# The adaLN gate summed on VectorE through the head turns, an S5 loop with two weight places, and S5 rows ordered by selection products, in a hybrid DeltaNet and S5 block

**Profile.** The page is one execution under the profiler, slowest core; times in us unless marked ns, Lnnn a source line. Parts: engine busy times, 40 slices in busy tenths (PEclk is TensorE's granted clock), DMA queues, the critical chain, the costliest instruction groups (busy, mean ns, idle before and its releaser), DMA issues. The chain is left out here.

```text
span 736.1 us, 9848 instructions; the slowest of 8 cores (720.4 to 736.1 us)
## 1 busy us (share of the span) xinstructions
PE 642.5 (87%) x3430; PEld 477.3 (65%) x3430; DVE 478.1 (65%) x1346; ACT 261.9 (36%) x643; POOL 160.3 (22%) x127
## 2 busy tenths in 40 slices
PE   2858799599977898999999999999999999999965
PEld 2433699576643375877787877877778878475532
DVE  1689899766412111878787887878878788675122
ACT  3535410223221134534644456344453444312110
POOL 1022593072100102421303222132131210101000
PEclk9878788688769998989999999999999999999968
DMA  8846200012139335210100201002010000548470
GB/s 261 267 133 193 68 30 0 1 21 43 38 114 327 140 118 171 87 58 29 58 30 28 88 28 59 30 29 86 30 56 33 1 30 1 172 127 298 123 284 29
DMA packets 22753, 68.44 MB, mean 93 GB/s; under 512 B 7344, under 2 KB 8176, under 8 KB 21424
## 3 DMA queue, kind: packets, MB, share of 16 engines
q1 hardware_dynamic: 21040, 63.57, 26.6%
q10 hardware_dynamic: 1664, 4.24, 1.7%
HBM read 65.80 MB, written 0.82 MB: 91 GB/s over the span
## 5 line engine op out<-in xcount | busy, mean ns | idle before, releaser
L165 PE MATMUL ps<-hH,wH 128*128 128x512 f32 (+1 forms) x320 | 133.7, 418 | 5.2 <-POOL wL L160 3.5
L167 PE MATMUL ps<-hH,wL 128*128 128x512 f32 (+1 forms) x320 | 119.9, 375 | 0.0
L166 PE MATMUL ps<-hL,wH 128*128 128x512 f32 (+1 forms) x320 | 119.4, 373 | 0.0
L160 POOL TENSOR_TENSOR wL<-raw,wH 128x1024 fp32r<-128x1024 f32 x27 | 65.6, 2431 | 170.2 <-ACT wH L155 170.2
L165 PEld LDWEIGHTS ps<-hH,wH 128*128 128x128 f32 x320 | 61.6, 192 | 14.9 <-issue 4.9
L167 PEld LDWEIGHTS ps<-hH,wL 128*128 128x128 f32 x320 | 61.2, 191 | 11.1
L166 PEld LDWEIGHTS ps<-hL,wH 128*128 128x128 f32 x320 | 61.8, 193 | 4.4
L1570 ACT ACTIVATE xs<-ps,cols 128x128 f32<-128x128 f32 x56 | 20.6, 368 | 119.2 <-PE ps L1425 119.1
L1241 PE MATMUL ps<-raw,hO 128*128 128x512 f32 x76 | 38.3, 607 | 1.3 <-DMA raw<-in_w_dram 1.3
L1748 DVE SCALAR_TENSOR_TENSOR kc<-cin_k,cw,kc 128x1024 f32<-128x1024 f32 x24 | 30.8, 1282 | 12.9 <-ACT kc L1505 12.4
L635 PE MATMUL ps<-wada,p 128*128 128x512 f32 x64 | 34.4, 696 | 3.2 <-DMA wada<-in_wada_dram 3.2
(11 more groups left out here) (397 smaller groups left out, 1385.4 us busy)
## 6 DMA issues: line engine op xcount, KB each, us to landing
raw<-in_w_dram SPq DMA_DIRECT2D x67, 512.0 KB, 4.3
wada<-in_wada_dram SPq DMA_DIRECT2D x8, 1024.0 KB, 7.7
wada<-in_wada_dram SPq DMA_DIRECT2D x2, 2048.0 KB, 19.3
rg<-g_scratch SPq DMA_DIRECT2D x8, 512.0 KB, 3.7
xr<-in_x_dram ACTq DMA_DIRECT2D x5, 512.0 KB, 8.4
xr<-in_x_dram SPq DMA_DIRECT2D x3, 512.0 KB, 8.1
kc<-in_w_dram SPq DMA_DIRECT2D x2, 512.0 KB, 6.4
cst<-in_cst_dram SPq DMA_DIRECT2D x1, 512.0 KB, 9.1
```

Of the source, the lines that this page charges most:

```text
L160: ins = eng.tensor_tensor(lo, raw_of(t), hi.bitcast(F32), ALU.subtract)
L165: pe.matmul(dst, lh, rh, start=first, stop=False)
L166: pe.matmul(dst, lh, rl, start=False, stop=False)
L167: return pe.matmul(dst, ll, rh, start=False, stop=last)
```

**Timings so far.**

- three runs, us: 779.86, 733.95, 737.22 (median 737.22)
- profiled execution, us: 737.88
- its span on the slowest core (core 5), us: 736.1; the eight cores 720.4 to 736.1
- mean granted TensorE clock by core: 0.914 (core 5) to 0.954 (core 0)
- busy on core 5, us (share): PE 642.5 (87%), DVE 478.1 (65%), ACT 261.9 (36%), POOL 160.3 (22%)
- moved by DMA on core 5: 68.44 MB, 93 GB/s over the span

**Computes.**

```python
mod = c @ w_ada[layer] + b_ada[layer]
shift, scale, gate = jnp.split(mod, 3, axis=-1)
h = rmsnorm(x) * (1.0 + scale[:, None, :]) + shift[:, None, :]
proj = h @ w_in[layer]
qkv, z_a, beta_in, a_in, u_s5, z_b, gate_a, gate_b = jnp.split(proj, split_idx, axis=-1)
y_a = deltanet_branch(qkv, z_a, beta_in, a_in, ...)
y_b = s5_branch(u_s5, z_b, ...)
merged = jax.nn.sigmoid(gate_a) * y_a + jax.nn.sigmoid(gate_b) * y_b
x = x + gate[:, None, :] * (merged @ w_out[layer])
return rmsnorm(x) * final_norm_w
```

**Patch.**

**The gate** leaves the S5 output stage. Turn b + 1 has a `gate_rows(b)` on DVE, at slot 4: `gateB += wgate_rows[b] * c[b]`, 128 rows of the gate's weight times a value of c per partition, accumulated over eight turns. SP loads the 512 KB for each into `gtan`, which is free until the last turns. In the tail two products with ones sum over the partitions and give every row the sum; ACT scales it.

**Turn 0.** The four z tiles get places of their own in buffers of the first head (TILES_TURN0), and k, q and v of head 0 take the ring, loaded in the S5 output stage. ACT and POOL split v first; TensorE makes the Gram matrices after half of v's units; ACT does the keys before z.

**The S5 loop.** The tables are four products. The weights of pass 0 are DVE's (`first_weights`), of passes 1 to 3 POOL's alone, in two places in turn (`dgw` and `raw[:,1]`), started by the signal that ends the tables. The skip term becomes a product with the identity onto the taps in PSUM; DVE forms the terms. `chunk_states` has two pairs of banks in turn. `decay_and_beta` moves behind the loop, half of it ahead of the second swap and half behind it.

**y.** Instead of the way through DRAM, `y_rows` sets y's rows in order with 8 products per pass on a selection matrix `sel`, into a PSUM bank (YB) that stays up through the barrier. The stage behind reads that bank. There z's third tile stands behind the transposes of gelu(y) and its fourth behind the GLU.

```diff
+TILES_TURN0 = range(TILE_DN + 2, TILE_DN + 2 + OWN_TILES)
...
+RING = [t for t in range(NTILES) if not any(t in tiles for tiles in TILES_APART)]
...
-            return raw[:, t % RW, :]
+            return raw[:, RING.index(t) % RW, :]
...
+            dgw2 = [dgw, raw[:, 1, :].rearrange("p (g c) -> p g c", g=CG)]
...
+                    pool.wait_ge(s5tab, NDVE)
                     for i in range(1, CT):
+                        w = dgw2[i % 2]
+                        if i >= 2:
+                            pool.wait_ge(wT_full, i - 1)
+                        pool.tensor_tensor(v4(w), Bb(0, i), Av(ua, i), ALU.mult).then_inc(p_done, 1)
+                        pool.wait_ge(w_ready, 2 + i)
+                        pool.tensor_tensor(v4(wt2), Bb(1, i), Av(va, i), ALU.mult).then_inc(p_done, 1)
+                        pool.wait_ge(p_done, PSTEPS * OUT_POOL + 2 * i)
+                        pool.tensor_tensor(v4(w), v4(w), v4(wt2), ALU.add).then_inc(w_ready, 1)
...
+                        pe.wait_ge(skipped, i + 1)
+                        for n in range(2):
+                            mm = pe.matmul(ps[0:GI, 6 + n, :].rearrange("p (g c) -> p g c", g=4)[:, :, 0:GI], cst[0:GI, IDENT, 0:GI],
+                                           skips[i % 3][:, 4 * n:4 * n + 4, :], start=False, stop=True)
...
-                        decay_and_beta(i)
...
+                    for i in range(CT // 2, CT):
+                        decay_and_beta(i)
                     pe.wait_ge(ba_copied, 1)
...
+                    def y_rows(i):
+
+                        if i == 0:
+                            pe.wait_ge(J_copied, 1)
+                            pe.wait_ge(ba_in, 64)
+                        pe.wait_ge(yo_done, 2 * i + 2)
+                        for j in range(STEP):
+                            mm = pe.matmul(ps[:, YB, i * P:(i + 1) * P], sel[:, STEP - 1 - j:STEP - 1 - j + P], yo[i % NY][:, j, :, :].rearrange("c g i -> c (g i)"),
+                                           start=(j == 0), stop=(j == STEP - 1))
+                        mm.then_inc(y_turned, 1)
...
+                    for dst, src, mag, n in ((areR, ct, mgk, OC), (aimR, st_, mgk, OC), (are2R, ct2, mgk2, NB), (aim2R, st2, mgk2, NB)):
+                        m[0] += 1
+                        tt(dst[:, :, ::-1], src[:, :, 0:n], mag[:, :, :].rearrange("p k g -> p g k"), ALU.mult).then_inc(s5tab, 1)
...
-                    powers(0)
+                    first_weights()
+                    for i in range(3):
+                        skip_term(i)
...
-                    sp.dma_start(y4[:, :], y_dram).then_inc(y_in, 16)
...
+                    for n in "kqv":
+                        load_w(sp, tile_of_head(0, n))
...
+                    z_rows(2)
                     pe.wait_ge(turned_out, 1)
...
-                    gate(0, 5)
+                    z_rows(3)
                     pe.wait_ge(yg_done, 2)
...
-                    gate(5, 16)
                     pe.wait_ge(turned_out, 2)
...
+                    dve.memset(gateB[:, :], 0.0).then_inc(gate_zero, 1)
...
+            raw_more[TILES_TURN0] = [kc[1][:, :], kc[2][:, :], flat(Y[1]), flat(kn[1])]
...
+                    def load_gate(k):
+                        if k:
+                            sp.wait_ge(S["gate_acc"], k)
+                        sp.dma_start(gtan[:, 0:D], a["wgate"][k]).then_inc(S["gate_w"], 16)
...
-                            units(pe, t, 24, 32)
+                            units(pe, t, 24, 28)
                             gram(t)
-                            units(pe, t, 32, UNITS_HEAD)
+                            units(pe, t, 28, UNITS_HEAD)
...
+                            split_hi(act, tile_of_head(t, "v"))
                             evict(t, "k", 0)
...
+                        dve.scalar_tensor_tensor(gateB[:, :], gtan[:, 0:D], cG[:, k:k + 1], gateB[:, :], ALU.mult, ALU.add).then_inc(S["gate_acc"], 1)
...
+                            if b < HEADS and s == GATE_SLOT:
+                                gate_rows(b)
...
+                    for n in range(2):
+                        mm = pe.matmul(ps[:, 6 + n, :], cst[:, ONES, :], gateB[:, half(n)], start=True, stop=True)
...
+                    act.activation(gateB[:, :], both(6), ACT.Copy, scale=0.5).then_inc(Z["gate_out"], 1)
```

More of the change, by code:

```diff
@@ L24 @@
 CW = 512
+YB = 1
 SUB = 16
@@ L36 @@
 NCOL = 7
[L39 removed]
+TILE_U, TILE_ZB, TILE_PB = 0, 4, 10
+TILES_ZB, TILES_GLU = (4, 5, 6, 9), (7, 8)
 TILE_DN = 14
@@ L87, with build_program @@
 AX = mybir.AxisListType.X
-def build_program(nc, a, out, y_dram, g_dram):
+def build_program(nc, a, out, g_dram):
     ctx = ExitStack()
@@ L116, in raw_of @@
         def raw_of(t):
-            for tiles in (TILES_S5B, TILES_LAST, TILES_TAIL):
+            for tiles in TILES_APART:
                 if t in tiles:
                     return raw_more[tiles][t - tiles[0]]
-            return raw[:, t % RW, :]
+            return raw[:, RING.index(t) % RW, :]
         def wait_landed(eng, t):
@@ L139, in load_w @@
             before = [n for n in range(t) if n % RL == t % RL]
-            if not any(t in tiles for tiles in (TILES_S5B, TILES_LAST, TILES_TAIL)):
-                before += [n for n in range(t) if n % RW == t % RW and n not in TILES_S5B and n not in TILES_LAST]
+            if t in RING:
+                before += RING[RING.index(t) % RW:RING.index(t):RW]
             for n in sorted({max([n for n in before if (n in SPLIT) == split], default=-1) for split in (True, False)} - {-1}):
@@ L397, in build_program @@
             dg_in = [sem(f"dg_in{n}") for n in range(NK)]
-            y_stored = [sem(f"y_stored{n}") for n in range(NY)]
+            y_turned = sem("y_turned")
             g8 = lambda i: slice(i * CG, (i + 1) * CG)
@@ L404, in build_program @@
             Av = lambda t, i: t[:, :, g8(i)].rearrange("p k g -> p g k").unsqueeze(3).to_broadcast([P, CG, STEP, GI])
-            skip = q[0:GI, NN:NN + CG * GI // GROUPS, :].rearrange("p a g -> p (a g)").rearrange("p (g i) -> p g i", g=CG)
+            skips = [q[0:GI, n:n + CG * GI // GROUPS, :].rearrange("p a g -> p (a g)").rearrange("p (g i) -> p g i", g=CG) for n in (LR, NN, MAG)]
             NTAB = 68
@@ L449, in _ @@
                     sp.dma_start(baW, a["wba"]).then_inc(ba_in, 16)
+                    sp.dma_start(sel[:, :], a["sel"]).then_inc(ba_in, 16)
                     sp.dma_start(dtb, a["dtb"]).then_inc(ba_in, 16)
                     sp.dma_start(alog, a["alog"]).then_inc(ba_in, 16)
-                    for t in range(RW, TILE_LATE):
-                        load_w(sp, t)
+                    load_w(sp, RW)
                     for i in range(CT):
@@ L462, in _ @@
                         sp.wait_ge(dg_in[n], 16 * STEP * CT // NK)
[L463 to L469 removed]
+                    sp.wait_ge(wT_full, CT)
+                    for t in range(RW + 1, TILE_LATE + 1):
+                        load_w(sp, t)
                     sp.wait_ge(g_stored, 16)
@@ L714, in _ @@
                         chunk_states(i)
+                    pe.wait_ge(own_done, CT)
+                    pe.wait_ge(k_in, 16)
+                    pe.matmul(ps[:, 1, 0:GROUPS * (OC - 1)], cst[:, JSWAP, :], flat(XO), start=True, stop=True).then_inc(J_full, 1)
+                    for i in range(CT // 2):
                         decay_and_beta(i)
-                    pe.wait_ge(own_done, CT)
-                    pe.matmul(ps[:, 1, 0:GROUPS * (OC - 1)], cst[:, JSWAP, :], flat(XO), start=True, stop=True).then_inc(J_full, 1)
                     pe.wait_ge(pre_done, 4 * CT)
@@ L1003, in _ @@
                 def _(sp):
-                    sp.dma_start(y4[:, :], y_dram).then_inc(y_in, 16)
                     sp.dma_start(glub[:, :], a["glub"]).then_inc(gate_in, 16)
-                    for n, tiles in enumerate((range(TILES_S5B[0], TILE_PB), range(TILE_PB, TILE_DN))):
-                        for t in tiles:
-                            load_w(sp, t)
-                        sp.dma_start(wada[:, n, :, :], a["wada"][2 * GATE + n]).then_inc(ada4_in[n], 16)
-                    for t in range(TILE_DN, TILE_DN + RW):
+                    for t in TILES_S5B:
@@ L1028, in _, with z_rows @@
-                    pe.wait_ge(own_ready, 1)
-                    for t in range(TILE_ZB, TILE_GLU):
+                    def z_rows(n):
+                        t = TILES_ZB[n]
                         wait_landed(pe, t)
                         for kk in range(2):
-                            k = 2 * (t - TILE_ZB) + kk
+                            k = 2 * n + kk
                             mm = pe.matmul(ps[:, 0, :], hO[:, k, :], raw_of(t)[:, kk * CW:(kk + 1) * CW], start=(k == 0), stop=(k == KT - 1))
```

214 lines of the change are left out of this document (97 added, 117 removed).

**Estimate beforehand.** TensorE was taken to bound the head turns and the S5 loop, gains lying where it waits. The terms 1.7 + 1.5 + 5.5 - 20.3 - 7.4 + 0 + 0.3 = -18.7 took 737.9 to 719.2 us, stated as 719, range 709 to 729.

**Outcome.** Run time went down by 2.6%.

The changed kernel took 716.24 us (median of 4 runs, 712.58 to 719.07), the kernel before 735.59 us (median of 4). The ratio is 0.9736 with a 95% interval of 0.9698 to 0.9775: 19.4 us faster, where 18.7 were forecast. The profiled execution of the changed kernel took 712.58 us, with a span of 710.5 us on core 4; the eight cores took 699.5 to 710.5 us.

What follows compares the result with a forecast made beforehand.

Steps and rivals of the forecast that it cites:

- Tables and first weights, +1.7: Before the first S5 transposes: cheaper tables, but GpSimd's products hold VectorE; TensorE starts 1.7 us later, ends -2.4 and +4.0.
- the end of +4.0: Before the S5 transposes: the last skip term also falls behind GpSimd's sum of 2.35 us; TensorE starts 4.0 us later.
- the second rival: At the first weights: the port lock holds VectorE for GpSimd's sum as well; 721.3 us in all, chance 0.10.
- The S5 loop, +1.5: S5 loop: skip products +1.4, a wait of 0.72 gone, beta rows' eviction open +1.2; sum +1.5 us, between 0 and +3.
- y's rows, +5.5: Behind the S5 loop: 64 records cost 9.1 us, eviction, DRAM store and barrier go; +5.5 us, between +1.0 and +9.9.
- The S5 output stage, -20.3: From the barrier to the output product: the gate's products and weight waits leave TensorE; -20.3 us, of -16 to -22.
- The first rival, the clock: S5 output stage: TensorE idles in gaps, so output product (+3.5) and first turn's start (+3.0) run slow; 725.5 us, chance 0.17.
- Turn 0, -7.4: First head turn: waits for v's split (3.46) and first Y (0.93) go, full clock gives 3.0; -7.4 us, of -2 to -8.
- The third rival: Turn 0: v's load, last in its queue, lands late; if it takes 10 us, 5 are lost: 724 us, chance 0.09.
- Gate rows, 0: Head turns: eight sums of 1.28 us each are hidden by VectorE's wait of 1.63 us for TensorE; 0 us.
- The rival with uncovered sums: Head turns: gate sums not covered and VectorE meets GpSimd's split, 29.4 us lost over eight turns; 748.6 us, chance 0.04.
- The tail, +0.3, of -1 to +1: Tail: two column-sum products fall into TensorE's 3.46 us of waiting, ScalarE's copy is on the path; +0.3 us.

Runs made afterwards that it cites:

- e12_after: The changed kernel unaltered, timed again beside the kernel before on another chip; ratio to the kernel before 0.9651.
- e1_apart: Changed kernel, but GpSimd waits until VectorE's first weights are ready and the three skip terms stand behind the copies; ratio to the kernel before 0.9611.
- e3_y_dram: Changed kernel, but y goes through DRAM again with the barrier behind the store, and no selection products; ratio to the kernel before 0.9606.
- e6_before_ones: Kernel before, with only the two products with ones added at the head of the tail, unread; ratio to the kernel before 0.9983.
- e10_gate_pe: Changed kernel, but TensorE makes the gate in the S5 output stage again, from 4 MB loaded there, without sums in the turns; ratio to the kernel before 0.9893.
- e9_fill: Changed kernel plus five unread products of constants in TensorE's gaps in the S5 output stage; ratio to the kernel before 0.9602.
- e8_split_late: Changed kernel, but ScalarE and GpSimd split v where the kernel before did, its tile keeping the early place; ratio to the kernel before 0.9666.
- e5_gate_twice: Changed kernel, but each gate row sum is made twice, one behind the other; ratio to the kernel before 0.9768.
- e11_together: Changed kernel with the edits of e1_apart, e3_y_dram and e9_fill, more tail fillers, hO before clearing gateB, y's first taps earlier; ratio to the kernel before 0.9501.

**Why the prediction was right, and where it was not.**

The total came out (19.4 us against 18.7), but that it came so near is partly luck. Three terms were off, all in the same direction: the S5 loop with y's rows (2.3 us better than forecast), the second turn (1.4) and the tail (2.3); against them the output stage won 1.2 us less. So the stages of the two profiled executions add up to 22.5 us, and the repetition gave 25.5 (0.0349 of 731.4). What brought the first medians to 19.4 was in part the clock of the S5 loop (e12_after), which the forecast took to be the same in both kernels. The places that it named are the right ones.

**Tables and first weights, +1.7.** Measured +2.0. VectorE is held by GpSimd's products as the forecast had it, and e1_apart gives the price: 4.0 us. Two details were otherwise, and nearly cancel: the four products take 3.2 us, not 2.2, since 224 elements cost 0.53 us and 512 1.07 in this form; and the hold is 3.5 us (1.84 on the second weight product, 1.66 on the skip terms), not 4.1. The rule cited from the Trainium skill (SBUF — State Buffer, "Who interferes with whom"), that the shared ports are held for a whole instruction, agrees with e1_apart, where skip terms of 0.28 us end right behind the sum. That the end of +4.0, and with it the second rival, did not come is a matter of order: in the changed kernel the skip terms got through ahead of the sum, and the copies behind them read PSUM.

**The S5 loop, +1.5, and y's rows, +5.5.** Together with the clearing of gateB 7.7 was forecast, 5.4 measured. The loop was mis-sized: with y through DRAM the stretch to z takes 66.55 us (e3_y_dram) against 66.0 in a kernel before (e6_before_ones), though the clearing of gateB ahead of hO alone adds 0.8. So the loop's own part is some -0.3 at the full clock, below the forecast's bound of 0. The forecast's own terms, 1.4 - 0.72 + 1.2, also add up to 1.9 and not to 1.5. The skip products took 1.6 us, as reckoned; what it had wrong are the waits. TensorE's waits on core 0 that only one of the two kernels has (total, times, longest), three in e6_before_ones, then three in e3_y_dram:

```profile
PE ps L698 <- DVE tab L924: 1.3, 2, 1.0
PE ps L720 <- DVE tab L924: 1.2, 1, 1.2
PE ps L749 <- DVE wada L946: 1.2, 1, 1.2
...
PE ps L742 <- ACT s5c L551: 1.1, 1, 1.1
PE ps L732 <- DVE mgk L926: 0.4, 1, 0.4
PE ps L685 <- POOL raw L613: 0.3, 1, 0.3
```

The forecast counted the third alone, as 0.72 us, from a core whose loop ran at 0.81; the 1.1 is its open eviction. The rows of y cost 4.3 us at the full clock, within the bounds of 1.0 to 9.9 and 1.2 under the value taken: their 64 records took 7.9 us there, where 9.1 were taken from a row at 0.81.

**The S5 output stage, -20.3.** Measured -19.8 from z, and about -19 with the clearing. e10_gate_pe shows the gate, with its loads, as the term that carries it (17 to 18 us). The first rival, the clock, came true in half: on three of the eight cores it took 10.2 to 11.1 us from the output product to turn 0 instead of 8.5, but the first turn started at the full clock everywhere (0.40 us a record behind the first). e9_fill shows the cause, TensorE's gaps just before, as the full clock came back on every core. Why only three cores fell stays open: the last two gaps, 2.21 and 0.69 us, are the same on all eight. The Trainium skill (TensorE: Matmul & The Clock Gate, "Part 1: The HAM clock gate") has the low level as the state after idling; these runs agree, with 0.61 us a record behind the gaps on core 4 and 0.44 with the gaps filled.

**Turn 0, -7.4.** Measured -7.0, and another -1.4 up to the second head's first level step, that the forecast left out. On four cores of the kernel before, core 5 among them, the wait of 0.93 us was followed by 8 us at a mean clock of 0.63 to 0.65, and the period to the second level step was 2.3 us longer than on the others, where the clock stayed full behind the same wait; why it fell on these four only was not tried. The third rival, v's load being late, had its condition nearly met (5.3 us into the turn), and cost nothing, as e8_split_late shows that even 17.5 us is early enough.

**Gate rows, 0.** As forecast, and for the reason given: the wait hides one sum and not two (e5_gate_twice). The rival with uncovered sums falls.

**The tail, +0.3, of -1 to +1.** Wrong in sign: -2.0. The 0.3 for ScalarE's copy is there (TensorE waits 0.66 us for the turned head instead of 0.37). But I had put the two column-sum products at nothing because they fall into TensorE's wait. They do more there: they keep its clock up, and the short products behind it run at the full level (four records take 1.98 us instead of 3.78 in the timelines of cores 4 and 5). e6_before_ones shows that those two products alone do it. So the step that failed here is the clock behind an idle wait, the same that cost 3.0 us in turn 0 and that the forecast did count there.

**What to carry to other kernels.**

When work leaves TensorE, price the clock of what stays: gaps of 2 us before a product cost 2.5 us here, and a few products that nobody reads, set into the waits, won 4.7 us (3.0 in the mean of the cores). They win little when they start behind idling themselves and hold up the product behind them, as in e11_together. When work moves to GpSimd beside VectorE, ask which VectorE instructions of that stretch read SBUF, and start GpSimd behind them, or put them where another engine's work covers them. A wait on a neighbour engine is a budget: one sum of 1.28 us fitted into 1.63 us for nothing, and a second cost 0.84 us a turn. And a forecast that comes near in the total is checked by its stages: here the total agreed while three stages did not.

**What the runs showed of the hardware.**

TensorE, nearly without a break in its work, was granted 0.81 of its clock through most of the S5 loop on some cores and 1.0 on others of the same execution. They came in pairs: cores 2 to 7 in the profile of the kernel before, 2 to 5 in that of the changed kernel, 0 and 1 in e1_apart, 4 and 5 in e11_together and e12_after, none in the eight other profiles. Two engines held each other: GpSimd's product took 3.07 us beside VectorE's instead of 2.02, and VectorE's 3.06 instead of 1.22. Selection products with 16 input rows cost per record about what other products of 128 columns do (2.42 / 16 = 0.15 us beside 2.27 / 16 = 0.14 on the same core), so the narrow contraction saved no time.
